# Two plain pairs ahead of the Strassen loop instead of three, an earlier norm matmul, early quadrants, and one address distance, in a two-layer encoder trunk

## The chip, the cores and the metric

The program runs on one NeuronCore of a Trainium2 chip. The metric is the time of one execution on the device in microseconds. Five engines work side by side and meet only at semaphores: TensorE (PE, with its weight loads as PEld), VectorE (DVE), ScalarE (ACT), GpSimd (POOL) and SyncE (SP), which issues the loads of the weights.

## The reference, cut to what matters

Two layers are computed on a sequence of 512 tokens of width 1024. Each layer is a half-weighted SwiGLU block, a mixer (attention in the even layer, a recurrence and attention in the odd one), and a second SwiGLU block. A last RMSNorm follows. There are thus four SwiGLU blocks, called FFN 0 to FFN 3 here in the order in which they run, and the change is inside them and in the norm ahead of the two mixers.

```
def rmsnorm(x, g):
    y = xf * lax.rsqrt(jnp.mean(xf * xf, axis=-1, keepdims=True) + RMS_EPS)
    return (y * g.astype(jnp.float32)).astype(x.dtype)

def swiglu(x, wg, wu, wd):
    return (jax.nn.silu(x @ wg) * (x @ wu)) @ wd
...
    for l in range(DEPTH):
        x = x + 0.5 * swiglu(rmsnorm(x, ffn1_norm[l]), ffn1_wg[l], ffn1_wu[l], ffn1_wd[l])
        h = rmsnorm(x, mix_norm[l])
...
        x = x + 0.5 * swiglu(rmsnorm(x, ffn2_norm[l]), ffn2_wg[l], ffn2_wu[l], ffn2_wd[l])
    return rmsnorm(x, final_norm)
```

All is in float32. The width of an FFN is 2816.

## The kernel before

**Three matmuls for one.** A float32 factor is split into a high part (rounded to the matmul's format by ACT) and the rest (DVE). `three` (L367 to L369) adds high by high, high by low and low by high. So there are `wh` and `wl` for the weights, `xgh` and `xgl` for the input, `tmh` and `tml` for sums of parts of it.

**Units and pairs.** Weights arrive as units of 128 by 2048 in `raw`, which like `wh` and `wl` has two halves. The 22 column tiles of an FFN are 11 pairs, and each pair has one gate unit and one up unit. Ahead of each FFN the input is multiplied by its gain only; the factor of the norm, `rB`, is applied later. It comes from the squares of the input: ACT squares, POOL adds eight squares up in `acc` (L454), a matmul with ones sums over the partitions (`norm_pe`, L458), ACT takes the root, DVE the reciprocal into `rB` (L469).

**Plain pairs.** The first `NS` pairs multiply the whole input, 96 matmuls of 512 columns each (two units, two tiles, eight blocks, three products). DVE multiplies the gate by `rB` into `tg` (L992), ACT takes the Silu into `sg`, POOL multiplies it by `rB` (L1043), and DVE multiplies that by the up part (L1011). Meanwhile DVE makes what the loop needs: the normed input `xn` (`normed`, L980), four differences of its quadrants (`right_sums`, L695) with their low parts (`sums_lo`, L708), the sums of the first weight unit (`left_sum`, L612) with low parts (`left_lo`, L594), and the low parts of three quadrants (`right_lo`, L721). Those three quadrants are written over `xgh` and `xgl`, so they wait until PE has read the plain input for the last time.

**The Strassen loop.** The other pairs take 14 products of half size for 16 (`STEPS`, 7 for each of two units), 168 matmuls of 256 columns a pass. Six products read the three quadrants, eight read the four differences. ACT and DVE split the left factors five or six products ahead. The first pass (`r` = 0) is written out; the rest is a loop of each engine. After it come 11 units of the down projection, and the sums into `x`.

**Places in memory.** The starts of the buffers are chosen by small pads (`tm_phase`, `ash_phase`). Counted within 256 bytes, the start of a moving tile lies 0 bytes from the start of its weight tile in the plain pairs and the down projection, 64 bytes in the products of the three quadrants, and 192 in those of the four differences.

**What sets the order.** Each engine's program is written out by hand, and an engine runs it in that order: a wait holds up all that is behind it on that engine. SP loads unit c once the low part of unit c-2 is done.

Of the kernel before, what the change touches and what calls it, by code (L numbers as in the profile page):

```python
# [49 lines left out]
NS = 3  # L50
# [14 lines left out]
def build_trunk(nc, xT, units, gains, consts, colvec, lamvec, rpb, ident_d, perm_d, rope_a, rope_d, masks_d, last_gain, out):  # L65
    ctx = ExitStack()
    with ctx:
# [38 lines left out]
        mc = sb("mc", [P, 2, 3, HALF], F32, ffn_mem)  # L106
        sb("ash_phase", [P, 16], F32, ffn_mem)
# [272 lines left out]
        def block_T2(pe, dsts, c, wait_x, step=256, m_step=P):  # L380

            s = c % 2
            for k in range(KD):
# [13 lines left out]
                if wait_x is None and k == KD // 2 - 1:  # L397
                    mm.then_inc(xg_free, 1)

# [75 lines left out]
        def ffn_up_pe(pe, f, B, n, p):  # L475
# [35 lines left out]
        def right(b, k):  # L511
# [4 lines left out]
            return right_tiles(xgh, i)[:, k, :], right_tiles(xgl, i)[:, k, :]  # L516
# [17 lines left out]
        def prod_pe(pe, f, B, r, j):  # L534
# [51 lines left out]
        def left_lo(dve, f, B, r, j):  # L586
# [5 lines left out]
            else:  # L592
                dve.wait_ge(s_hi, left_count(f, r, j) - (3 if first and j < 4 else 0))
# [3 lines left out]
        def left_sum(dve, f, B, r, x_, i):  # L597
# [8 lines left out]
            if x_:  # L606
                dve.wait_ge(s_lo, left_count(f, r, (4, 2, 3, 5)[i]) - (3 if first and i in (1, 2) else 0))
# [89 lines left out]
        def right_part(i):  # L697

            rows, cols = ((slice(0, 4), slice(0, HALF)), (slice(4, 8), slice(0, HALF)), (slice(4, 8), slice(HALF, SEQ)))[i]
            return right_tiles(xgh, i), right_tiles(xgl, i), xn[:, rows, cols]  # L700
# [9 lines left out]
        def right_hi(act, f, B, i):  # L710
            if i == 0:
                act.wait_ge(xg_free, f + 1)
            else:
                act.wait_ge(w_half, 2 * (B + 2 * NS))
# [3 lines left out]
        def right_lo(dve, f, i):  # L718
            dve.wait_ge(s_hi, (7 + 12 * RP) * f + 9 + i)
# [219 lines left out]
        def ffn_act(act, f, B, n, last):  # L939
            for p in range(NS):  # L940
                if B or p:
                    split_hi(act, B + 2 * p + 1)
                if p == 0:
                    norm_act(act, n, 4)
                for m in range(2):
# [4 lines left out]
                if p == 1:  # L950
                    for t in range(4):
                        sums_hi(act, f, t)
            for j in range(4):
                left_hi(act, f, B, 0, j)
            right_hi(act, f, B, 0)
            right_hi(act, f, B, 1)
            right_hi(act, f, B, 2)
# [20 lines left out]
        def ffn_dve(dve, f, B, n, last):  # L978
# [7 lines left out]
            dve.wait_ge(rstd, n + 1)  # L986
            for p in range(NS):
# [5 lines left out]
                if p < NS - 1 and B + p:  # L993
                    split_lo(dve, B + 2 * p + 2)
                if p == 0:
                    for k in range(4):
# [1762 lines left out]
```

## Time and profile before

| | us |
|---|---|
| median of 3 runs | 1906.36 (1903.53 to 1907.53) |
| the profiled execution | 1905.84 |
| its span, from the first instruction to the last | 1904.0 |
| PE busy in it | 1870.8 |
| DVE busy | 1308.3 |
| ACT busy | 920.9 |
| POOL busy | 222.8 |

The profiled execution lies 0.5 us under the median of the runs. Of its own time 1.84 us lies outside the span. A matmul's end is modelled and matmuls overlap in the profile, so how long a stream of them takes is read from starts and not from busy times.

### The profile page before, as it was taken

The page shows a single profiled execution, that of the slowest core. Times are in us where ns is not written, and L with a number is a line of the kernel's source. Part 1 is how long each engine was busy: PE and PEld are TensorE (multiplying, and loading weights), DVE is VectorE, ACT ScalarE, POOL GpSimd, SP SyncE. Part 2 cuts the span into 40 slices and gives each one's busy share as a digit, 9 for nine tenths or more (in the row PEclk, how much of TensorE's full clock was granted, in tenths as well). Part 3 has the DMA queues.
Part 4 walks back from the last instruction along what each step waited for, and adds up shares of the span by engine and source line. Part 5 has one row for each costly group of instructions (what it writes and reads, how often), then busy time and mean ns, then how long its engine had stood idle before and what let it go on. Part 6 is the DMA issues. An engine that isn't in the chain of part 4 may idle for free.

```text
span 1904.0 us, 31629 instructions
## 1 busy us (share of the span) xinstructions
PE 1870.8 (98%) x11410; PEld 1647.6 (87%) x11410; DVE 1308.3 (69%) x1921; ACT 920.9 (48%) x1589; POOL 222.8 (12%) x205
## 2 busy tenths in 40 slices
PE   8999999999999999999999999999999999999998
PEld 7899988778888889998888999888776788999887
DVE  7899843567556678984367989535796677989434
ACT  4555532427556445552343555334487543555323
POOL 0100000210233210000021000002146221000002
PEclk9999999999999999999999999999999999999999
DMA  5133332222211223233222233322321022332321
GB/s 179 68 111 110 110 110 93 99 89 54 92 45 45 97 79 112 88 116 128 88 88 89 89 115 105 133 88 89 118 72 45 23 70 85 111 110 91 130 101 65
DMA packets 36718, 177.72 MB, mean 93 GB/s; under 512 B 12560, under 2 KB 14096, under 8 KB 16160
## 3 DMA queue, kind: packets, MB, share of 16 engines
q1 hardware_dynamic: 34496, 173.24, 26.6%
q10 hardware_dynamic: 1952, 2.85, 0.5%
q8 instruction: 50, 0.82, 0.2%
q0 software_dynamic: 192, 0.59, 0.1%
q14 instruction: 28, 0.23, 0.0%
HBM read 174.56 MB, written 2.10 MB: 93 GB/s over the span
## 4 chain that ended last, share of the span: by engine, by line
PE 91%; DVE 4%; ACT 2%; issue 1%; DMA 1%; POOL 0%; ACTq 0%; POOLq 0%; DVEq 0%
PE ps L367 29%; PE ps L369 28%; PE ps L368 28%; PE ps L1702 1%; DVE wl L295 1%; ACT wh L291 1%; PE ps L1725 1%; PE ps L1234 1%; PE ps L1306 1%; DMA raw<-in_units 1%; DVE u L2515 0%; PE ps L1433 0%; PE ps L1296 0%; PE ps L1216 0%; DVE xgl L420 0%
## 5 line engine op out<-in xcount | busy, mean ns | idle before, releaser
L367 PE MATMUL ps<-xgh,wh 128*128 128x256 f32 (+1 forms) x1472 | 494.1, 336 | 8.9 <-DVE xgl L721 4.0
L369 PE MATMUL ps<-xgh,wl 128*128 128x256 f32 (+1 forms) x1472 | 488.7, 332 | 0.0
L368 PE MATMUL ps<-xgl,wh 128*128 128x256 f32 (+1 forms) x1472 | 488.7, 332 | 0.0
L295 DVE TENSOR_TENSOR wl<-raw,wh 128x2048 fp32r<-128x2048 f32 (+1 forms) x92 | 212.6, 2311 | 338.9 <-ACT wh L291 338.7
L368 PE MATMUL ps<-tml,wh 128*128 128x256 f32 (+1 forms) x1344 | 411.1, 306 | 0.0
L369 PE MATMUL ps<-tmh,wl 128*128 128x256 f32 (+1 forms) x1344 | 411.0, 306 | 0.0
L367 PE MATMUL ps<-tmh,wh 128*128 128x256 f32 (+1 forms) x1344 | 410.8, 306 | 0.0
L291 ACT ACTIVATE wh<-raw 128x2048 fp32r<-128x2048 f32 (+1 forms) x92 | 174.7, 1898 | 345.1 <-PE ps L369 343.9
L367 PEld LDWEIGHTS ps<-xgh,wh 128*128 128x128 f32 x1472 | 276.4, 188 | 41.9 <-issue 5.5
L368 PEld LDWEIGHTS ps<-xgl,wh 128*128 128x128 f32 x1472 | 276.1, 188 | 29.2 <-issue 2.2
L369 PEld LDWEIGHTS ps<-xgh,wl 128*128 128x128 f32 x1472 | 276.4, 188 | 27.7
L369 PEld LDWEIGHTS ps<-tmh,wl 128*128 128x128 f32 x1344 | 255.1, 190 | 12.5
L367 PEld LDWEIGHTS ps<-tmh,wh 128*128 128x128 f32 x1344 | 252.4, 188 | 12.4
L368 PEld LDWEIGHTS ps<-tml,wh 128*128 128x128 f32 x1344 | 252.2, 188 | 12.5
L594 DVE TENSOR_TENSOR wl<-ws,wh 128x512 fp32r<-128x512 f32 x256 | 175.1, 685 | 22.6 <-ACT wh L583 22.6
L583 ACT ACTIVATE wh<-ws 128x512 fp32r<-128x512 f32 x256 | 157.0, 625 | 34.2 <-PE ps L369 18.8
L618 ACT ACTIVATE mc<-ps 128x256 f32<-128x256 f32 x192 | 73.4, 382 | 195.6 <-PE ps L369 195.6
L454 POOL TENSOR_TENSOR acc<-acc,sqt 128x512 f32<-128x512 f32 x35 | 52.4, 1497 | 922.1 <-ACT sqt L443 918.2
L367 PE MATMUL ps<-ash,wh 128*128 128x512 f32 (+1 forms) x400 | 153.2, 383 | 1.6 <-DVE wl L295 1.6
L369 PE MATMUL ps<-ash,wl 128*128 128x512 f32 (+1 forms) x400 | 152.3, 381 | 0.0
L368 PE MATMUL ps<-asl,wh 128*128 128x512 f32 (+1 forms) x400 | 152.2, 381 | 0.0
L594 DVE TENSOR_TENSOR wl<-raw,wh 128x512 fp32r<-128x512 f32 x192 | 131.2, 685 | 0.0
(318 smaller groups left out, 2660.8 us busy)
## 6 DMA issues: line engine op xcount, KB each, us to landing
raw<-in_units SPq DMA_DIRECT2D x160, 1024.0 KB, 4.9
out<-xg SPq DMA_DIRECT2D x4, 512.0 KB, 2.6
relb<-in_rpb SPq DMA_DIRECT2D x64, 24.0 KB, 2.1
x<-in_xT ACTq DMA_DIRECT2D x2, 512.0 KB, 7.0
x<-in_xT SPq DMA_DIRECT2D x2, 512.0 KB, 7.7
raw<-in_units SPq DMA_DIRECT2D x2, 256.0 KB, 5.5
raw<-in_units ACTq DMA_DIRECT2D x2, 256.0 KB, 9.6
xg<-in_last_gain ACTq DMA_DIRECT2D x1, 512.0 KB, 3.5
```

Of the source, the lines that this page charges most:

```text
L291: nc.scalar.activation(wh[:, c % 2, 0:n], raw[:, c % 2, 0:n], ACT.Copy).then_inc(w_hi, 1)
L295: nc.vector.tensor_tensor(wl[:, c % 2, 0:n], raw[:, c % 2, 0:n], wh[:, c % 2, 0:n].bitcast(F32), ALU.subtract).then_inc(w_lo, 1)
L367: nc.tensor.matmul(dst, lh, rh, start=first, stop=False, skip_group_check=onto)
L368: nc.tensor.matmul(dst, lh, rl, start=False, stop=False, skip_group_check=onto)
L369: return nc.tensor.matmul(dst, ll, rh, start=False, stop=last, skip_group_check=onto)
L454: nc.gpsimd.tensor_tensor(acc[:, :], acc[:, :], sqt[:, b % 2, :], ALU.add).then_inc(sq_sum, 1)
L583: ins = nc.scalar.activation(slot(wh, B, j), operand(B, j), ACT.Copy)
L594: ins = nc.vector.tensor_tensor(slot(wl, B, j), operand(B, j), slot(wh, B, j).bitcast(F32), ALU.subtract)
L618: nc.scalar.activation(mc[:, x_, (A11, S2, S1).index(a), :], ps[:, 4 * x_, 0:HALF], ACT.Copy).then_inc(s_copy, 1)
L1234: mm = nc.tensor.matmul(ps[:, b + m, :], qb[r, a, t * P:(t + 1) * P], kb[r, a, :], start=s == 0, stop=s == 2)
L1306: mm = nc.tensor.matmul(ps[:, 6 + u % 2, 0:P], aT_of(aT, u)[:, k, :], va[:, k, a * P:(a + 1) * P], start=k == 0, stop=k == TT - 1)
L1702: mm = nc.tensor.matmul(ps[:, mla_bank(i) + t, :], q[:, t * P:(t + 1) * P], k, start=half == 0 and s == 0, stop=half == 1 and s == 2)
```

## The change

`NS` goes from 3 to 2, so two pairs are plain and nine run through the Strassen products. Four things go with it. The norm's matmul with ones stands inside the first unit, behind its fifth of eight blocks, in FFN 1 to 3 and ahead of both mixers (`block_T2(..., norm)`); FFN 0 keeps its place. DVE makes all eight blocks of `xn` directly behind the reciprocal. The quadrants B21 and B22 get buffers of their own, `bqh` and `bql`, and are split before the plain input is free; only B11 still goes over `xgh` and `xgl`. B11 now lies 192 bytes behind the start (48 elements, before 16), and by the sizes ahead of them the new buffers lie at 192 as well: all moving tiles of the loop are at one distance from the weights.

```
-NS = 3
+NS = 2
...
+        bqh = sb("bqh", [P, 2, 4, HALF], F32R, ffn_mem)
+        bql = sb("bql", [P, 2, 4, HALF], F32R, ffn_mem)
...
                 if wait_x is None and k == KD // 2 - 1:
                     mm.then_inc(xg_free, 1)
+                if norm and k == KD // 2:
+                    norm_pe(pe, norm, 4)
...
             if p == 0:
-                block_T2(pe, (ps[:, 0, :], ps[:, 1, :]), c0, 8 * n, P, 1024)
-                if n:
-                    norm_pe(pe, n, 4)
+                block_T2(pe, (ps[:, 0, :], ps[:, 1, :]), c0, 8 * n, P, 1024, n)
...
-        def right_tiles(buf, i):
-
-            o = 16 + (0, 8, 4)[i] * HALF
-            return buf[:, :, :].rearrange("p k s -> p (k s)")[:, o:o + 4 * HALF].rearrange("p (k n) -> p k n", k=4)
+        def right_tiles(i):
+
+            if i:
+                return bqh[:, i - 1], bql[:, i - 1]
+            return tuple(m[:, :, :].rearrange("p k s -> p (k s)")[:, 48:48 + 4 * HALF].rearrange("p (k n) -> p k n", k=4)
+                         for m in (xgh, xgl))
...
             elif first and j < 2:
-                pe.wait_ge(s_lo, (7 + 12 * RP) * f + 9 + j)
+                pe.wait_ge(s_lo, (7 + 12 * RP) * f + 11)
...
                 if p == 0:
                     norm_act(act, n, 4)
+                else:
+                    for t in range(4):
+                        sums_hi(act, f, t)
+                    right_hi(act, f, 1)
+                    right_hi(act, f, 2)
...
             dve.wait_ge(rstd, n + 1)
+            for k in range(KD):
+                normed(k)
             for p in range(NS):
...
-            block_T2(pe, (ps[:, 0, :], ps[:, 1, :]), BO, 32)
-            norm_pe(pe, 4, 4)
+            block_T2(pe, (ps[:, 0, :], ps[:, 1, :]), BO, 32, norm=4)
```

The order of DVE's work in an FFN decides when PE may go on, so it is shown in full. These are DVE's rows of FFN 1 before, from the reciprocal to the low part of B11 (`a` is the buffer that holds `xn`, the differences and the products of gate and up; `ws` the sums of a weight unit).

```order
L469 RECIPROCAL rB<-sqt 128x512
L992 TENSOR_TENSOR tg<-ps,rB 128x512 x2
L295 TENSOR_TENSOR wl<-raw,wh 128x2048
L980 SCALAR_TENSOR_TENSOR a<-x,gain,rB 128x512 x4
L1011 TENSOR_TENSOR a<-ps,sg 128x512 x2
L295 TENSOR_TENSOR wl<-raw,wh 128x2048
L980 SCALAR_TENSOR_TENSOR a<-x,gain,rB 128x512 x4
L992 TENSOR_TENSOR tg<-ps,rB 128x512 x2
L295 TENSOR_TENSOR wl<-raw,wh 128x2048
L695 TENSOR_TENSOR a<-a 128x1024 x4
L708 TENSOR_TENSOR tml<-a,tmh 128x1024 x4
L1011 TENSOR_TENSOR a<-ps,sg 128x512 x2
```

In that listing three more rows on `tg`, `ws` and `wl` and then the three rows on `xgl` follow in the third pair. These are DVE's rows of FFN 1 in the changed kernel, from the reciprocal to the sums of the first weight unit of the loop.

```order
L473 RECIPROCAL rB<-sqt 128x512
L983 SCALAR_TENSOR_TENSOR a<-x,gain,rB 128x512 x8
L997 TENSOR_TENSOR tg<-ps,rB 128x512 x2
L297 TENSOR_TENSOR wl<-raw,wh 128x2048
L700 TENSOR_TENSOR a<-a 128x1024 x4
L1013 TENSOR_TENSOR a<-ps,sg 128x512 x2
L297 TENSOR_TENSOR wl<-raw,wh 128x2048
L713 TENSOR_TENSOR tml<-a,tmh 128x1024 x4
L997 TENSOR_TENSOR tg<-ps,rB 128x512 x2
L724 TENSOR_TENSOR bql<-a,bqh 128x1024 x2
L617 TENSOR_TENSOR ws<-raw 128x512
```

All eight rows that make `xn` have moved ahead of the first `tg`, the differences and their low parts stand in the first pair instead of the second, and the low parts of B21 and B22 ahead of the sums `ws` instead of behind the last pair. In FFN 0 the same rows stand without the two of `wl` that the start has already made.

## Rows read from the trace of the kernel before

**Rows 1.** The profile's page: the span and PE's busy time.

```profile
span 1904.0 us, 31629 instructions
PE 1870.8 (98%) x11410; PEld 1647.6 (87%) x11410; DVE 1308.3 (69%) x1921; ACT 920.9 (48%) x1589; POOL 222.8 (12%) x205
```

**Rows 2.** Timeline of PE in FFN 1: start us, us, instruction, releaser of a wait.

```profile
658.01 0.39 PE L367 MATMUL ps<-xgh,wh 128*128 128x512 f32 x1
...
679.77 0.39 PE L367 MATMUL ps<-xgh,wh 128*128 128x512 f32 x1
...
722.59 0.28 PE L367 MATMUL ps<-xgh,wh 128*128 128x256 f32 x1
...
742.37 0.28 PE L367 MATMUL ps<-xgh,wh 128*128 128x256 f32 x1
```

**Rows 3.** Timeline of PE in FFN 2: the first matmuls of two passes.

```profile
1087.84 0.28 PE L367 MATMUL ps<-xgh,wh 128*128 128x256 f32 x1
...
1107.22 0.28 PE L367 MATMUL ps<-xgh,wh 128*128 128x256 f32 x1
```

**Rows 4.** Timeline of PE, second product of the first pass: FFN 0, then FFN 1.

```profile
81.97 0.28 PE L368 MATMUL ps<-xgl,wh 128*128 128x256 f32 x1
...
83.22 0.28 PE L367 MATMUL ps<-tmh,wh 128*128 128x256 f32 x1
...
702.83 0.28 PE L369 MATMUL ps<-xgh,wl 128*128 128x256 f32 x1
704.11 0.39 PE L367 MATMUL ps<-xgh,wh 128*128 128x256 f32 x1 [1.00 <-DVE xgl L721]
```

**Rows 5.** Timeline of PE and DVE in FFN 0, end of the first pair.

```profile
35.53 0.47 PE L367 MATMUL ps<-xgh,wh 128*128 128x512 f32 x1 [1.52 <-DVE tg L992]
...
35.30 4.82 DVE L980 SCALAR_TENSOR_TENSOR a<-x,gain,rB 128x512 f32<-128x512 f32 x4
```

**Rows 6.** Timeline of DVE in FFN 1, from the reciprocal's end to the low part of B11.

```profile
651.39 1.29 DVE L992 TENSOR_TENSOR tg<-ps,rB 128x512 f32<-128x512 f32 x2
655.20 2.41 DVE L295 TENSOR_TENSOR wl<-raw,wh 128x2048 fp32r<-128x2048 f32 x1 [2.51 <-ACT wh L291]
657.53 2.73 DVE L980 SCALAR_TENSOR_TENSOR a<-x,gain,rB 128x512 f32<-128x512 f32 x4
...
674.50 4.75 DVE L695 TENSOR_TENSOR a<-a 128x1024 f32<-128x1024 f32 x4
679.16 4.62 DVE L708 TENSOR_TENSOR tml<-a,tmh 128x1024 fp32r<-128x1024 f32 x4
683.71 1.28 DVE L1011 TENSOR_TENSOR a<-ps,sg 128x512 f32<-128x512 f32 x2
...
691.46 0.68 DVE L612 TENSOR_TENSOR ws<-raw 128x512 f32<-128x512 f32 x1
...
692.79 1.79 DVE L612 TENSOR_TENSOR ws<-raw 128x512 f32<-128x512 f32 x1
...
697.63 1.22 DVE L721 TENSOR_TENSOR xgl<-a,xgh 128x1024 fp32r<-128x1024 f32 x1
```

**Rows 7.** Timeline, the norm: PE in FFN 1 and 2 and the even mixer, POOL's sums.

```profile
642.15 0.39 PE L367 MATMUL ps<-xgh,wh 128*128 128x512 f32 x1
...
988.23 0.39 PE L367 MATMUL ps<-xgh,wh 128*128 128x512 f32 x1
...
371.59 0.47 PE L367 MATMUL ps<-xgh,wh 128*128 128x512 f32 x1 [0.64 <-DVE wl L295]
...
632.80 5.61 POOL L454 TENSOR_TENSOR acc<-acc,sqt 128x512 f32<-128x512 f32 x4 [4.11 <-ACT sqt L443]
...
978.15 11.70 POOL L454 TENSOR_TENSOR acc<-acc,sqt 128x512 f32<-128x512 f32 x7 [284.12 <-ACT sqt L443]
```

**Rows 8.** A long wait of PE in the odd mixer, and a stretch behind it (columns: stretch, us, busy of PE, PEld, DVE, ACT, POOL, granted clock, DMA share, GB/s).

```profile
1377.43 0.47 PE L367 MATMUL ps<-uh,wh 128*128 128x512 f32 x1 [3.65 <-ACT iu L2283]
...
1379.00:1382.00 3.00, 3.00 (x9) 2.35 (x8) 3.00 (x2) 1.66 (x4) 2.18 (x2) 0.50 0.67 279
```

More of the change, by code:

```diff
@@ L378, in block_T, with block_T2 @@
             return mm
-        def block_T2(pe, dsts, c, wait_x, step=256, m_step=P):
+        def block_T2(pe, dsts, c, wait_x, step=256, m_step=P, norm=None):
             s = c % 2
@@ L592, in left_lo @@
             else:
-                dve.wait_ge(s_hi, left_count(f, r, j) - (3 if first and j < 4 else 0))
+                dve.wait_ge(s_hi, left_count(f, r, j) - (1 if first and j < 4 else 0))
             ins = nc.vector.tensor_tensor(slot(wl, B, j), operand(B, j), slot(wh, B, j).bitcast(F32), ALU.subtract)
@@ L606, in left_sum @@
             if x_:
-                dve.wait_ge(s_lo, left_count(f, r, (4, 2, 3, 5)[i]) - (3 if first and i in (1, 2) else 0))
+                dve.wait_ge(s_lo, left_count(f, r, (4, 2, 3, 5)[i]) - (1 if first and i in (1, 2) else 0))
             elif not first:
@@ L699, in right_part @@
             rows, cols = ((slice(0, 4), slice(0, HALF)), (slice(4, 8), slice(0, HALF)), (slice(4, 8), slice(HALF, SEQ)))[i]
-            return right_tiles(xgh, i), right_tiles(xgl, i), xn[:, rows, cols]
+            return *right_tiles(i), xn[:, rows, cols]
         def sums_hi(act, f, t):
@@ L949, in ffn_act @@
                     split_hi(act, B + 2 * p + 2)
[L950 to L952 removed]
             for j in range(4):
                 left_hi(act, f, B, 0, j)
[L955 to L957 removed]
+            right_hi(act, f, 0)
             left_hi(act, f, B, 0, 4)
@@ L992, in ffn_dve @@
                     nc.vector.tensor_tensor(tg[:, m, :], ps[:, m, :], rB[:, :], ALU.mult).then_inc(tg_done, 1)
-                if p < NS - 1 and B + p:
-                    split_lo(dve, B + 2 * p + 2)
                 if p == 0:
-                    for k in range(4):
-                        normed(k)
-                if p == 1:
+                    if B:
+                        split_lo(dve, B + 2)
                     right_sums(dve, f)
-                    for t in range(4):
-                        sums_lo(dve, f, t)
-                if p == NS - 1:
+                else:
+                    right_lo(dve, f, 1)
+                    right_lo(dve, f, 2)
                     for i in range(4):
@@ L1012, in ffn_dve @@
                                             ALU.mult).then_inc(a32_done, 1)
-                if p < NS - 1:
-                    split_lo(dve, B + 2 * p + 3)
                 if p == 0:
-                    for k in range(4, KD):
-                        normed(k)
-            right_lo(dve, f, 1)
-            right_lo(dve, f, 2)
+                    split_lo(dve, B + 3)
+                    for t in range(4):
+                        sums_lo(dve, f, t)
             left_lo(dve, f, B, 0, 4)
```

12 lines of the change are left out of this document (5 added, 7 removed).

## The prediction

> **What bounds the kernel now.** I read the profile's page first, then the timeline of PE with the starts of its matmuls, then the timelines of DVE, POOL and ACT around each of PE's waits. The reader should see in the page that PE is busy for 1870.8 of 1904.0 us [rows 1]: time comes only from fewer or closer matmuls, and each wait of PE counts in full. In PE's timeline, a plain pair of FFN 1 takes 679.77 - 658.01 = 21.76 us, which is 96 matmuls of 0.2267 us, and a pass of the loop 742.37 - 722.59 = 19.78 us, 168 matmuls of 117.7 ns [rows 2]. FFN 2 is different: its pass takes 19.38 us [rows 3], though the instructions are the same. The 0.40 us fall on the 96 matmuls of the four differences, 4.2 ns each, so these run there at about 113.5 ns and those of the quadrants at 117.7 as elsewhere. There are two cadences, a short and a long one.
>
> **Fewer plain pairs.** Each FFN replaces 21.76 us by 19.78 [rows 2], which gives 4 x 1.98 = 7.9 us. I count all loops at the long cadence first and treat cadences at the end; that takes away what FFN 2 has now, 7 x 0.40 and some 0.2 in its first pass, so +3.0 us.
>
> **Early quadrants.** Before, the second product waits for the low part of B21, which can be made only once the last plain matmul has read `xgh`: 704.11 - 702.83 less one matmul is 1.16 us [rows 4], and all four FFNs show it. With buffers of their own the wait goes: -4.6 us.
>
> **DVE ahead of the second pair.** What is late next is DVE. All eight `normed` now stand ahead of the first `tg`, at 2.73 / 4 = 0.68 us each [rows 6], 5.4 us. In FFN 0 nothing pays for it, since the norm stays where it was and PE already waits there for `tg`, until 35.53 [rows 5]: +5.4 us. In FFN 1 to 3 the norm starts 18 matmuls earlier, 4.1 us, so the reciprocal ends at 647.3 instead of 651.4 and `tg` starts at 652.7. The split of the next gate unit follows 3.8 us behind `tg` (ACT's two Silus and its split lie between) and takes 2.4 [rows 6], so it ends at 658.9, and PE, free at 658.01 [rows 2], waits 0.9 us. The sum is 5.4 + 3 x 0.9 = +8.1 us.
>
> **DVE ahead of the loop.** Then DVE must do in one pair what it did in two, and the first product waits for its last piece, the low part of B11. From the split on: four differences 4.66, two products 1.3, the next split 2.3, four low parts 4.55, two `tg` 1.3, two quadrants 2.4, `ws` and `wl` of the first unit 5.1 (697.63 - 691.46 less 1.1 for a blocked operation), B11 1.2 [rows 6]. With 0.08 of overlap between groups this is 22.4 us against 21.8 of the pair on PE, so PE waits at least 0.6 us in each FFN. It is more where POOL works at the same time: `normed` x4 took 4.82 us in FFN 0 under two POOL operations [rows 5] and 2.73 in FFN 1 without [rows 6], 1.05 us for each. POOL's two products on `sg` come right behind `tg`, where DVE now goes on to the quadrants and `ws`, so I take both as blocking: 2.7 us in FFN 1 to 3. In FFN 0 the first pair's two meet the differences as well: 4.8 us. The sum is 3 x 2.7 + 4.8 = +12.9, with a lower end of 4 x 0.6 = 2.4 if nothing is blocked. Once product 0 starts, DVE is no further behind than now, because the two quadrants that followed it are done.
>
> **The earlier norm.** The matmul with ones needs POOL's sum. In FFN 2 POOL ends at 978.15 + 11.70 = 989.85 and PE reaches the new place at 988.23 [rows 7], so PE waits 1.7 us with the release. FFN 3 and the odd mixer stand alike. In FFN 1 the sum is done at 638.4, ahead of 642.15, and nothing is lost. In the even mixer PE already waits 0.6 us behind the norm, until 371.59, for a split that does not depend on it [rows 7], so 1.1 are left. Together +6.2 us. DVE's chain moves with PE there, so the 0.9 above stays.
>
> **The clock.** After a wait of 3.65 us the granted clock fell to 0.50, the 1.2 GHz level, for the 3 us from 1379.00 on [rows 8], which costs 1.5 us. Both waits of FFN 0 are longer (5.4 and 4.8). The first is covered, since PE waits for DVE again; for the second I take 0.8, between 0 and 1.5.
>
> **Sum at the long cadence.** -7.9 + 3.0 - 4.6 + 8.1 + 12.9 + 6.2 + 0.8 = +18.5, on the profiled execution's 1905.84: 1924.3 us. This execution lies 0.5 us under the median of the runs, and I leave that in the range.
>
> **One address distance.** Where does the cadence come from? In FFN 0 the second product (quadrant, 64 bytes) starts again after its wait and runs 11 matmuls in 83.22 - 81.97 us, 113.6 ns each [rows 4]: the short cadence. The next products, at 192, are long, and so is the rest of FFN 0. FFN 2 holds the short cadence for whole passes, but only at 192 [rows 3]. So both distances can run short, a restart after a wait chooses, and a step between distances can end it. After the change no step is left within the loop: what product 0 starts with, after its new wait, can last for nine passes. A loop that runs short saves 168 x 4.2 ns = 0.70 us a pass, 6.3 us an FFN. With four loops short the time is 1899.1, with three 1905.4, with two 1911.7, with none 1924.3.
>
> The Trainium skill, page "SBUF — State Buffer", section "Who interferes with whom", says that TensorE's two read ports, for moving data and for weights, are independent and that TensorE never waits on another reader. By that rule the distance between the two tiles would mean nothing, and this part of the change would give back none of the 18.5 us. The two cadences of one instruction stream in the trace speak against it, but do not say that the distance is the reason.
>
> **The likeliest.** Three or four short loops: 1902 us, the middle of the two. I choose this over two of four because nothing in the trace leaves the short cadence without a wait or a change of distance, so a loop that enters late still stays. Chance 0.50. Its own range is 1895 to 1908.
>
> **Rivals.**
> - *Two loops short, each by its restart.* 1911.7 us. For it: of the four restarts at the second product, FFN 0 is short [rows 4] and FFN 1 goes on at the long cadence of its passes [rows 2]. Against it: these restarts are at 64. Chance 0.18. It turns into the likeliest with one more short loop.
> - *The distance does nothing, slower than before.* The cadence comes from something else, FFN 2 keeps its advantage of 3.0 and the rest stay long: 1924.3 - 3.0 = 1921 us. For it: three of four FFNs run long now, also in the products at 192. Against it: FFN 0's change of cadence falls on a change of distance. This, with no or one short loop, has a chance of 0.20. It decides as soon as fewer than two loops are short.
> - *DVE is not late.* If POOL's operations do not meet DVE's (0.6 for each first product), 10.5 us fall away: with two short loops 1901 us, with four 1889. For it: POOL's row is short and ACT stands between. Against it: the one `ws` operation at 692.79 took 1.79 us under POOL [rows 6]. Chance 0.12.
>
> **How the numbers follow.** A measurement of this kernel can tell about 0.2% (3.8 us) from no change. Of the likeliest, four loops (0.28) end faster and three (0.22) about half and half between same and faster; two loops split between same and slower; the third case is slower; the last is mostly faster. That gives faster 0.42, same 0.26, slower 0.32. The range 1892 to 1920 leaves out the ends with all loops long, and those with four short and DVE in time.
>
> **What the changed profile would show.** Passes of 19.04 to 19.1 us in the loops that are short and 19.78 in the others, with no pass at 19.38. No wait at the second product, but one for `xgl` at the first, of 0.6 to 2.7 us (4.8 in FFN 0). PE waiting for `tg` in FFN 0 until about 40.9, and for `wl` at the second pair of FFN 1 to 3. Waits of 1.7 us ahead of the norm matmul in FFN 2, FFN 3 and the odd mixer, none in FFN 1. The prediction is wrong if the loops are all long, if a third cadence appears, or if DVE reaches B11 before PE does.

## The result, and the profile after

The changed kernel takes 1918.32 us (median of 6 runs, 1913.20 to 1919.93) against 1905.76 us before (6 runs beside it): ratio 1.0059, 95% interval 1.0044 to 1.0075. This ratio and those below are estimated from the fast runs of both kernels and are not the quotient of two medians. The changed kernel is 0.6% slower, where 1902 us and faster was forecast. Its profiled execution took 1919.08 us.

The profile's page has the span and PE's busy time, against [rows 1]:

```profile
span 1917.3 us, 32770 instructions
PE 1865.4 (97%) x11698; PEld 1652.1 (86%) x11698; DVE 1351.2 (70%) x2025; ACT 944.8 (49%) x1661; POOL 224.7 (12%) x197
```

PE is busy 5.4 us less and the span is 13.3 us longer. To find where the time went, I cut PE's timeline in each FFN at the first product, at the first matmul behind the last product, and at the end of the down projection. The table leaves out the down projections (119.6 us each in both kernels) and what follows the last of them (the same within 0.1 us). Predicted is the sum of the prediction's terms for the stretch, with all four loops short (1899.1 us).

| stretch | before | after | change | predicted |
|---|---|---|---|---|
| start to the first product of FFN 0 | 79.17 | 66.87 | -12.3 | -10.8 |
| even mixer, opening of FFN 1 | 342.71 | 329.67 | -13.0 | -17.1 |
| opening of FFN 2 | 66.41 | 50.22 | -16.2 | -16.5 |
| odd mixer, opening of FFN 3 | 288.13 | 273.38 | -14.8 | -14.8 |
| loop of FFN 0 | 160.06 | 175.38 | +15.3 | +12.3 |
| loop of FFN 1 | 160.09 | 177.01 | +16.9 | +12.3 |
| loop of FFN 2 | 157.25 | 177.04 | +19.8 | +15.3 |
| loop of FFN 3 | 160.09 | 177.56 | +17.5 | +12.3 |

Three of the four openings are within 0.3 us of the prediction or better; the other has the slow stretch told of below, and all four together are 2.9 us over. The loops are 17.3 us over. PE's timeline of FFN 1 has the first matmuls of four passes, from the second on (start us, us, instruction), against [rows 2]:

```profile
710.67 0.28 PE L369 MATMUL ps<-xgh,wh 128*128 128x256 f32 x1
...
729.71 0.28 PE L369 MATMUL ps<-xgh,wh 128*128 128x256 f32 x1
...
749.27 0.28 PE L369 MATMUL ps<-xgh,wh 128*128 128x256 f32 x1
...
769.06 0.28 PE L369 MATMUL ps<-xgh,wh 128*128 128x256 f32 x1
```

The passes take 19.04, 19.56 and 19.79 us. All four FFNs show the same: every loop starts at the short cadence, in all 14 products (113.3 ns a matmul; in FFN 2 and 3 once the slow clock told of below has ended), and turns to the long one for the rest at product 8 of pass 4 (counted from 0) in FFN 0, 2 in FFN 1, 5 in FFN 2 and 4 in FFN 3. What happens at product 8 is read in PE, ACT and DVE in pass 2 of FFN 2, the first of that loop with a stop there:

```profile
1088.91 0.28 PE L371 MATMUL ps<-tmh,wl 128*128 128x256 f32 x1
1089.11 0.39 PE L369 MATMUL ps<-tmh,wh 128*128 128x256 f32 x1
1089.33 0.28 PE L370 MATMUL ps<-tml,wh 128*128 128x256 f32 x1
...
1087.63 0.63 ACT L629 ACTIVATE sg<-tg 128x512 f32<-128x512 f32 x1 [1.59 <-DVE tg L644]
1088.17 0.61 ACT L588 ACTIVATE wh<-ws 128x512 fp32r<-128x512 f32 x1
1088.69 0.36 ACT L623 ACTIVATE mc<-ps 128x256 f32<-128x256 f32 x1
...
1087.10 0.42 DVE L644 TENSOR_TENSOR tg<-ps,mc 128x256 f32<-128x256 f32 x1
```

Product 8 adds to the bank of product 6, so PE waits for ACT's copy of product 6 (`copy_act`, L623). The copy ends at 1089.05 and PE goes on 0.06 us later, after a stop of 0.09 us and a slow first matmul. The copy is late because the first Silu of the pass stands ahead of it on ACT, and that waits 1.59 us for DVE's sum of product 5. The stop is small; what it does is restart PE, and after the first (FFN 1), third or fourth such restart the stream runs at 117.8 ns and stays there. In FFN 0 the copy ends 0.15 us ahead of product 8 and costs passes 2 and 3 only 0.03 us each, but pass 4 turns at product 8 all the same.

In the long passes before, the same copy was in time. ACT's copy and PE's product 8 in a pass of FFN 1 before:

```profile
732.87 0.37 ACT L618 ACTIVATE mc<-ps 128x256 f32<-128x256 f32 x1
...
733.89 0.28 PE L367 MATMUL ps<-tmh,wh 128*128 128x256 f32 x1
```

The margin is 733.89 - 733.24 = 0.65 us there. In the changed kernel it is 0.58, 0.36 and 0.05 us in passes 0 to 2 of FFN 1: at the short pace PE gains on ACT and DVE by 0.2 to 0.3 us a pass until it meets the copy.

The openings, in PE's, DVE's and POOL's timelines (FFN 0, FFN 1, FFN 2's norm matmul, DVE and POOL of FFN 1), against [rows 4 to 7]:

```profile
40.77 0.77 PE L369 MATMUL ps<-xgh,wh 128*128 128x512 f32 x1 [6.82 <-DVE tg L997]
...
667.17 0.50 PE L369 MATMUL ps<-xgh,wh 128*128 128x512 f32 x1 [0.69 <-DVE wl L297]
...
688.83 0.39 PE L371 MATMUL ps<-xgh,wl 128*128 128x512 f32 x1
691.51 0.39 PE L369 MATMUL ps<-xgh,wh 128*128 128x256 f32 x1 [2.29 <-DVE xgl L724]
...
997.04 1.12 PE L462 MATMUL ps<-acc,ones 128*128 128x512 f32 x2 [1.75 <-POOL acc L458]
...
683.82 1.67 DVE L617 TENSOR_TENSOR ws<-ws,raw 128x512 f32<-128x512 f32 x1
685.41 1.78 DVE L617 TENSOR_TENSOR ws<-raw 128x512 f32<-128x512 f32 x1
...
681.06 5.58 POOL L1042 TENSOR_TENSOR sg<-sg,rB 128x512 f32<-128x512 f32 x2 [16.09 <-ACT sg L955]
```

The waits that were foretold are there: `tg` in FFN 0, `wl` at the second pair of FFN 1 to 3, B11's low part (`xgl`) at the first product, POOL's sum at the norm. The clock, in stretches of FFN 0, the even mixer and FFN 2 (columns as in [rows 8]):

```profile
42.50:45.00 2.50, 2.50 (x7) 1.94 (x7) 2.47 (x3) 2.48 (x3) 2.50 (x1) 0.50 0.00 0
562.00:566.00 4.00, 4.00 (x19) 3.46 (x17) 0.63 (x2) 3.04 (x8) 2.50 (x4) 0.50 0.00 0
1038.40:1042.00 3.60, 3.60 (x18) 3.60 (x19) 2.96 (x5) 1.00 (x3) 0.00 (x0) 0.54 0.00 0
```

It stood at 1.2 GHz behind the wait of FFN 0, but also behind the waits of 2.45 us at the first products of FFN 2 and 3, where matmuls of 256 columns started 213 ns apart for 3 us: 1.6 us in each. The stretch in the even mixer cost 4.3 us; the instructions there are those of before, and the other kernels below lose between nothing and 3.1 us at the same place, so this is not put down to the change.

### The profile page after: what moved, and what is told of

It is laid out like the page before. It is cut to its first block, busy times and chain, and to the rows that moved or that the text cites. A ratio compares the mean times of both kernels' runs of the same rounds, so it can differ in the third digit from the quotient of the medians.

```text
span 1917.3 us, 32770 instructions
## 1 busy us (share of the span) xinstructions
PE 1865.4 (97%) x11698; PEld 1652.1 (86%) x11698; DVE 1351.2 (70%) x2025; ACT 944.8 (49%) x1661; POOL 224.7 (12%) x197
## 4 chain that ended last, share of the span: by engine, by line
PE 81%; DVE 12%; ACT 3%; issue 2%; POOL 2%; DMA 1%; ACTq 0%; POOLq 0%; DVEq 0%
PE ps L369 26%; PE ps L371 25%; PE ps L370 25%; DVE wl L297 2%; ACT wh L293 2%; PE ps L1701 1%; POOL acc L458 1%; DVE a L983 1%; DVE tml L713 1%; DVE ws L617 1%; PE ps L1724 1%; PE ps L1233 1%; DVE rB L473 1%; PE ps L1305 1%; DMA raw<-in_units 1%
## 5 line engine op out<-in xcount | busy, mean ns | idle before, releaser
L369 PE MATMUL ps<-tmh,wh 128*128 128x256 f32 (+1 forms) x1472 | 446.4, 303 | 0.0
L369 PE MATMUL ps<-xgh,wh 128*128 128x512 f32 (+1 forms) x864 | 312.1, 361 | 21.6 <-DVE xgl L724 8.8
L371 PE MATMUL ps<-xgh,wl 128*128 128x512 f32 (+1 forms) x864 | 306.3, 355 | 0.0
L370 PE MATMUL ps<-xgl,wh 128*128 128x512 f32 (+1 forms) x864 | 306.1, 354 | 0.0
L369 PEld LDWEIGHTS ps<-xgh,wh 128*128 128x128 f32 x864 | 163.5, 189 | 51.2 <-DVE xgl L724 10.5
L623 ACT ACTIVATE mc<-ps 128x256 f32<-128x256 f32 x216 | 82.4, 382 | 230.1 <-PE ps L371 230.1
L370 PEld LDWEIGHTS ps<-xgl,wh 128*128 128x128 f32 x864 | 163.7, 189 | 24.4 <-issue 2.4
L371 PEld LDWEIGHTS ps<-xgh,wl 128*128 128x128 f32 x864 | 164.2, 190 | 22.9
L369 PE MATMUL ps<-bqh,wh 128*128 128x256 f32 x576 | 161.2, 280 | 0.0
L370 PE MATMUL ps<-bql,wh 128*128 128x256 f32 x576 | 161.1, 280 | 0.0
L371 PE MATMUL ps<-bqh,wl 128*128 128x256 f32 x576 | 161.1, 280 | 0.0
```

The lines of the kernel that those rows point to most:

```text
L369: nc.tensor.matmul(dst, lh, rh, start=first, stop=False, skip_group_check=onto)
L370: nc.tensor.matmul(dst, lh, rl, start=False, stop=False, skip_group_check=onto)
L371: return nc.tensor.matmul(dst, ll, rh, start=False, stop=last, skip_group_check=onto)
L623: nc.scalar.activation(mc[:, x_, (A11, S2, S1).index(a), :], ps[:, 4 * x_, 0:HALF], ACT.Copy).then_inc(s_copy, 1)
```

## The experiments

Theory A: one distance lets a loop run short, and a wait of PE ends it; in the changed kernel this is the wait for the copy of product 6, behind the Silu. Rival B: the distance does nothing, and a cadence won at the entry fades by itself. Each kernel is compared with runs of the kernel before on the same chip, whose median lay between 1904.04 and 1907.42 us. What is read in a trace holds for the one profiled execution of each kernel.

**The distance undone.** B11 and the two new buffers go back to 64 bytes.

```
+        sb("bq_phase", [P, 32], F32, ffn_mem)
         bqh = sb("bqh", [P, 2, 4, HALF], F32R, ffn_mem)
...
-        sb("ash_phase", [P, 16], F32, ffn_mem)
+        sb("ash_phase", [P, 48], F32, ffn_mem)
...
-            return tuple(m[:, :, :].rearrange("p k s -> p (k s)")[:, 48:48 + 4 * HALF].rearrange("p (k n) -> p k n", k=4)
+            return tuple(m[:, :, :].rearrange("p k s -> p (k s)")[:, 16:16 + 4 * HALF].rearrange("p (k n) -> p k n", k=4)
```

> The changed kernel with one part undone: the three quadrants start 64 bytes behind their weight tiles again (B11 at 16 elements, a pad ahead of the two new buffers), the four differences stay at 192. Theory A (the one distance gives the short cadence): no whole pass at 19.04 us; passes of 19.78, perhaps 19.39 in one FFN. The changed kernel's loops now save 11 us against all-long passes, so about 1929 us, or 1926 if one FFN keeps short differences. Rival B (the distance does nothing, the wait at the loop's first product gives the short cadence and it fades by itself): first passes at 19.04 as in the changed kernel, and 1918 us.

1925.84 us (4 runs), ratio 1.0114 (1.0098 to 1.0129). In the profiled execution (1918.76, the fastest of the four) no pass takes 19.04 us: FFN 0 and 1 run at 19.79, FFN 2 and 3 at 19.39, with 113.3 ns in the differences and 117.8 in the quadrants. So B falls: the stops at the entry are like those of the changed kernel (1.7 to 2.6 us), and without the one distance they give no short pass.

**The Silu behind the copy.** One line of ACT's order in the loop of the changed kernel:

```
-                if j == 5:
+                if j == 6:
                     silu_act(act, f, r, 0)
```

> The changed kernel with one line of ACT's order altered: in each pass the first Silu stands behind the copy of product 6 and no longer ahead of it. Theory A (the short cadence lasts until a wait; the wait at product 8, which needs that copy, ends it): no wait at product 8, all 36 passes but the last of each FFN at 19.04 us, which saves 3.4, 5.0, 3.4 and 3.9 us in FFN 0 to 3, together 15.7: about 1902.6 us. Rival B (the cadence fades by itself after some passes): passes turn to 19.79 as before and the time stays at 1918 us. If something else is late next, passes between 19.04 and 19.79 with a wait at another product.

1905.43 us (12 runs, 1897.86 to 1915.79), ratio 1.0008 (0.9988 to 1.0027). PE and ACT in the second pass of FFN 1:

```profile
706.41 0.28 PE L369 MATMUL ps<-xgh,wh 128*128 128x256 f32 x1
...
725.45 0.28 PE L369 MATMUL ps<-xgh,wh 128*128 128x256 f32 x1
...
716.13 0.38 ACT L623 ACTIVATE mc<-ps 128x256 f32<-128x256 f32 x1 [1.29 <-PE ps L371]
716.41 0.62 ACT L629 ACTIVATE sg<-tg 128x512 f32<-128x512 f32 x1
```

The copy now waits only for PE. In the profiled execution (1901.28) all 28 passes between the first and the last of each FFN take 19.04 us, the margin at product 8 is 0.78 us in each of 36 passes, and the loops take 173.8, 172.2, 172.2 and 173.6 us against the predicted 172.4. The 12.9 us between the medians of the two kernels go with this one line. The other executions, up to 1915.79 us, have no profile; whether a loop of theirs starts long is not known.

**The distance alone, and with the Silu moved, on three plain pairs.** Two kernels: the kernel before with 48 for 16 in `right_tiles`, and the same with the edit above.

> The kernel before with one part of the change alone: the three quadrants start 48 elements into their buffers and not 16, so all moving tiles of the loop lie at 192 bytes; three plain pairs and their order of work stay. Theory A: passes of 19.04 us behind the restart at the second product, then the wait at product 8 and the long cadence after some passes, as in the changed kernel: 6 to 10 us saved, about 1898 us. Rival B (the distance does nothing): passes of 19.79 in FFN 0, 1 and 3 and of 19.39 in FFN 2 as before, 1906 us.

1908.98 us (12 runs), ratio 1.0016 (1.0004 to 1.0028). PE and ACT in the first pass of FFN 0:

```profile
91.08 0.28 PE L369 MATMUL ps<-tmh,wl 128*128 128x256 f32 x1
91.44 0.35 PE L367 MATMUL ps<-tmh,wh 128*128 128x256 f32 x1
...
90.93 0.36 ACT L618 ACTIVATE mc<-ps 128x256 f32<-128x256 f32 x1
```

FFN 0, 1 and 3 start short behind the wait at the second product, stop 0.25 us at product 8 in the very first pass, and are long from there on. FFN 2 starts long and so loses the 19.39 of before. The distance alone, with the Silu in its old place, is worth nothing; my 6 to 10 us were too much.

> The kernel before with the one distance and with the first Silu of a pass behind the copy of product 6: three plain pairs, late quadrants and the late norm stay. Theory A: all passes but the last of each FFN at 19.04 us; against before that is 5.9 us in each of FFN 0, 1 and 3 and 3.0 in FFN 2, together 20.7: about 1885 us, faster than both kernels. Rival B: 1906 us.

1894.48 us (6 runs, 1885.20 to 1900.20), ratio 0.9940 (0.9917 to 0.9964). Passes of FFN 0 and of FFN 1:

```profile
99.41 0.28 PE L367 MATMUL ps<-xgh,wh 128*128 128x256 f32 x1
...
118.45 0.28 PE L367 MATMUL ps<-xgh,wh 128*128 128x256 f32 x1
...
718.32 0.28 PE L367 MATMUL ps<-xgh,wh 128*128 128x256 f32 x1
...
738.11 0.28 PE L367 MATMUL ps<-xgh,wh 128*128 128x256 f32 x1
```

FFN 0 and 2 run at 19.04 us from the restart to the end, FFN 1 and 3 at 19.79 from the restart to the end. One instruction stream has both cadences, and which one a loop takes changes at the restart. Where FFN 0 stopped at product 8 and turned long without the moved Silu, it stays short to its end with it. The fastest run, 1885.2, is what four short loops were expected to give.

**Early quadrants.** The kernel before with `bqh` and `bql`, once at 64 bytes and without other edits, once with the one distance and the Silu moved.

> The kernel before with the early quadrants alone: B21 and B22 in buffers of their own and split ahead of the sums of the first weight unit, both still 64 bytes behind their weight tiles; three plain pairs, late norm, distances and ACT's order as before. The prediction's term (the wait of 1.16 us at the second product of each FFN goes): 4 x 1.16 = 4.6 us, about 1901.5 us against 1906. Rival (the wait moves: the two quadrants, 2.4 us of DVE, now stand ahead of the first product): a wait of up to 2.4 us at the first product and 1906 us or more.

1906.39 us (12 runs), ratio 0.9998 (0.9988 to 1.0008). The wait is gone and no other takes its place: the first pass takes 19.79 instead of 21.05 us in FFN 1. But FFN 2 now runs at 19.79 throughout, its loop 158.82 against 157.25 us: with the wait went the restart behind which it had had its short differences. In its profiled execution (1906.83) a slow stretch in the even mixer took another 3.1 us.

> Three plain pairs with all that helped so far: the one distance, the first Silu of a pass behind the copy of product 6, and the early quadrants; norm and normed blocks as before. Theory C (a loop keeps the cadence in which it starts, and without a wait at its entry it goes on in the short cadence of the plain pairs): all loops at 19.04 us a pass, no wait at the first two products, 1906 - 20.7 - 4.6 = about 1880 us. Rival D (the cadence is drawn anew at every wait, and in any case at the change from the plain pairs to the loop, as in two of the four loops of the earlier run with three plain pairs): one to three loops at 19.79, 6 us more for each: 1886 to 1898 us.

1906.54 us (12 runs), ratio 1.0000 (0.9990 to 1.0010). FFN 1's first and second pass:

```profile
703.69 0.28 PE L369 MATMUL ps<-xgh,wh 128*128 128x256 f32 x1
...
723.48 0.28 PE L369 MATMUL ps<-xgh,wh 128*128 128x256 f32 x1
```

No wait at the entry, and all 32 passes at 19.79 us or, the last ones, above. Theory C falls, and so does D in its numbers: without a stop at the entry, no loop is short.

**A wait put in.** The same kernel with a wait of PE at the first product for DVE's product of gate and up, which PE does not need yet; first for one of the two, then for both:

```
             if first and j == 0:
                 pe.wait_ge(tg_done, 2 * NS * (f + 1))
+                pe.wait_ge(a32_done, 22 * f + 2 * NS - 1)
```

> The kernel with three plain pairs, one distance, Silu behind the copy and early quadrants, in which all loops ran long, with one wait more: the first product of an FFN also waits for DVE's first product of the last plain pair (gate times up), which ends about 0.9 us behind PE's last plain matmul. Theory G (with one distance both cadences can run; a loop that PE enters without a stop runs long, and a restart from a wait turns most loops to the short one): a wait of 0.9 us at each loop's first product, and three or four loops at 19.04 us a pass: 1906.5 + 4 x 0.9 - 6.0 x 3 to 4, which is 1886 to 1892 us, faster than the run before it although PE waits more. Rival (the short cadence comes from something else in the order of two plain pairs): all loops at 19.79 and 1910 us.

1905.94 us (12 runs, 1889.25 to 1909.94), ratio 0.9973 (0.9953 to 0.9993). FFN 1 and FFN 2:

```profile
704.40 0.36 PE L369 MATMUL ps<-xgh,wh 128*128 128x256 f32 x1 [0.20 <-DVE a L1019]
...
724.26 0.28 PE L369 MATMUL ps<-xgh,wh 128*128 128x256 f32 x1
...
1049.65 0.36 PE L369 MATMUL ps<-xgh,wh 128*128 128x256 f32 x1 [0.20 <-DVE a L1019]
...
1068.79 0.28 PE L369 MATMUL ps<-xgh,wh 128*128 128x256 f32 x1
```

The same stop of 0.36 us is followed by a long loop in FFN 0 and 1 and by a short one, 19.04 us a pass, in FFN 2 and 3. Two loops that were long without this useless wait are short behind it; theory G's direction holds and its "three or four" does not.

> The kernel with three plain pairs in which PE waits at the loop's first product, with the longer wait: for both of DVE's products of the last plain pair and not for the first alone. The wait becomes about 1.0 us instead of 0.36. Theory J (a longer stop makes the short cadence sure): all four loops at 19.04 us a pass and executions close together, 1906.5 + 4 x 1.0 - 4 x 6.0 = about 1886.5 us, faster than 1891.65. Rival K (each restart is a draw, whatever the wait): two or three loops short, 1893 to 1899 us with executions 10 us and more apart.

1905.91 us (12 runs, 1893.89 to 1913.62), ratio 0.9994 (0.9973 to 1.0015). The stop is 1.04 us, and one loop of four is short. Theory J falls; a longer stop does not make it sure.

**Other distances.** The changed kernel with the Silu moved and all pads taken out (0 bytes), and the kernel with three plain pairs and no wait at the entry with 64, 128, 160 and 224 bytes for 192 (`tm_phase`, `ash_phase` and the offset of B11 set to match).

> The changed kernel with the Silu behind the copy, with the pads removed, so that all moving tiles of the loop start 0 bytes from their weight tiles within 256, like those of the plain pairs, and no longer 192. Theory E (that the loop has one distance throughout is what matters, not which one): passes of 19.04 us and 1905 us as with 192. Rival F (192 itself gives the short cadence): passes of 19.79 us or longer, 36 x 0.75 = 27 us more, 1932 us or above.

1939.88 us (4 runs), ratio 1.0161 (1.0143 to 1.0180). All loops run at 20.16 us a pass, 120.0 ns a matmul, behind waits at the entry as long as those at 192. Theory E falls: one distance is not enough, it has to be the right one.

> The kernel with three plain pairs, Silu behind the copy and early quadrants, in which PE enters the loops without a wait, with all moving tiles of the loop 64 bytes from their weight tiles and no longer 192. Theory H (the cadence without a restart depends on the distance, and some distance runs short by itself): passes of 19.04 us at one of 64, 128, 160 and 224, which gives 1906.5 - 4 x 6.0 = 1882 us. Rival (every distance but 0 has both cadences, and a loop entered without a stop runs long): passes of 19.79 us and 1906 us.

> As the run above, with all moving tiles 128 bytes from their weight tiles. Theory H: passes of 19.04 us and 1882 us at one of the four distances. Rival: passes of 19.79 us and 1906 us.

> As the run above, with all moving tiles 160 bytes from their weight tiles. Theory H: passes of 19.04 us and 1882 us at one of the four distances. Rival: passes of 19.79 us and 1906 us.

> As the run above, with all moving tiles 224 bytes from their weight tiles. Theory H: passes of 19.04 us and 1882 us at one of the four distances. Rival: passes of 19.79 us and 1906 us, or of 20.16 us and 1918 us as at 0 bytes.

| bytes | us, median | ratio (95%) | ns a matmul in the loops |
|---|---|---|---|
| 64 | 1905.61 (10 runs) | 1.0004 (0.9987 to 1.0020) | 117.8 |
| 128 | 1920.23 (5) | 1.0079 (1.0051 to 1.0107) | 120.0 |
| 160 | 1911.19 (10) | 1.0037 (1.0022 to 1.0051) | 118.6 |
| 224 | 1910.85 (10) | 1.0025 (1.0010 to 1.0040) | 118.3 |

Theory H falls: none of these distances runs short without a stop. The distance does set the pace of a loop entered without one, and 128 costs as much as 0.

**The opening: order of DVE, POOL beside it, place of the norm.** Three edits on the changed kernel with the Silu moved (1905.43 us).

```
-            for k in range(KD):
+            for k in range(KD if f else 0):
                 normed(k)
...
                         split_lo(dve, B + 2)
+                    for k in range(0 if f else KD):
+                        normed(k)
                     right_sums(dve, f)
```

> The changed kernel with the Silu behind the copy of product 6, and in FFN 0 alone the eight normed blocks behind the first products tg instead of ahead of them. The prediction's term (5.4 us of DVE's work ahead of tg hold PE up in FFN 0): PE waits 1.7 us at the second pair of FFN 0 instead of 7.0, and the slow matmuls behind that wait (about 2.2 us) are gone: 7 us less than the same kernel without this, about 1898 us. Rival (DVE's work is only shifted): the wait comes back at the first product of FFN 0, which then waits 7 us instead of 2.5, and the time stays at 1905 us.

1910.19 us (12 runs, 1899.56 to 1923.86), ratio to the kernel before 1.0026 (1.0005 to 1.0046). FFN 0:

```profile
35.40 0.47 PE L369 MATMUL ps<-xgh,wh 128*128 128x512 f32 x1 [1.50 <-DVE tg L997]
...
50.76 0.79 PE L369 MATMUL ps<-xgh,wh 128*128 128x512 f32 x1 [4.24 <-DVE wl L297]
...
67.07 0.39 PE L369 MATMUL ps<-xgh,wh 128*128 128x256 f32 x1 [2.73 <-DVE xgl L724]
```

The wait for `tg` is short again, and 4.4 us come back one unit later, at the split of the last unit; the first product starts at 67.07 as in the kernel without this edit (67.05). The rival is right in its sum, though the wait comes back at the split and not at the first product: from the reciprocal on FFN 0 goes at DVE's pace, and an order that serves one wait feeds another. The median says nothing on this edit: in the profiled execution (1921.60) FFN 1 to 3, which it does not touch, ran long.

The second edit leaves 8 of 512 columns of POOL's product:

```
-                nc.gpsimd.tensor_tensor(sg[:, m % 2, :], sg[:, m % 2, :], rB[:, :], ALU.mult).then_inc(s2_done, 1)
+                nc.gpsimd.tensor_tensor(sg[:, m % 2, 0:8], sg[:, m % 2, 0:8], rB[:, 0:8], ALU.mult).then_inc(s2_done, 1)
```

> The changed kernel with the Silu behind the copy of product 6, in which POOL multiplies only 8 of the 512 columns of sg by rB (so the product of gate and up lacks the norm's factor in the others). It takes POOL's work from beside DVE's and nothing else. The prediction's term (POOL's two operations block DVE for 1.05 us each ahead of the loop): the wait at the first product falls from 2.45 to about 0.4 us in FFN 1 to 3, the clock no longer falls there, 1905 - 8 - 3 = about 1894 us. Rival (POOL's operations don't block DVE, DVE's own row is longer than predicted): waits of 2.45 us and 1905 us.

1903.49 us (5 runs, 1899.14 to 1909.69), ratio 0.9962 (0.9944 to 0.9981). FFN 1:

```profile
688.47 0.39 PE L369 MATMUL ps<-xgh,wh 128*128 128x256 f32 x1 [0.22 <-DVE xgl L724]
...
682.86 0.69 DVE L617 TENSOR_TENSOR ws<-ws,raw 128x512 f32<-128x512 f32 x1
683.47 0.68 DVE L617 TENSOR_TENSOR ws<-raw 128x512 f32<-128x512 f32 x1
```

The two sums that took 1.67 and 1.78 us take 0.69 and 0.68, and the stop at the first product is 0.39 us instead of 2.45. That is the prediction's 1.05 us for each POOL operation, and somewhat less than its lower end of 0.6 for the pair without them. The time gains less than expected, and in the profiled execution (1909.69, the slowest of the five) three loops ran long: FFN 0 enters without a stop, FFN 2 and 3 with the short one.

The third edit moves the norm's matmul of FFN 1 to 3 behind its unit again.

> The changed kernel with the Silu behind the copy, and in FFN 1 to 3 the norm's matmul behind the first unit again (the mixers keep it early). By the prediction DVE's chain moves with PE: the waits of 1.7 us ahead of the norm matmul in FFN 2 and 3 go, but the reciprocal comes later, 4.1 us against PE in FFN 1 and 2.4 in FFN 2 and 3, and the wait at the second pair grows by as much: 4.1 + 2 x 0.7 = 5.5 us more, with slow matmuls behind the longer waits perhaps 8, so 1911 to 1914 us. Rival (the early norm only adds waits): 3.3 us less, about 1902 us.

1918.97 us (10 runs, 1905.18 to 1933.25), ratio 1.0051 (1.0023 to 1.0078). FFN 1, second pair:

```profile
673.24 0.79 PE L369 MATMUL ps<-xgh,wh 128*128 128x512 f32 x1 [4.72 <-DVE wl L297]
```

The stop there is 4.88 us in FFN 1 to 3 instead of 0.85 to 0.98. In FFN 1 this is the 4.0 us by which the chain starts later; in FFN 2 and 3 3.9 us come in for the 1.6 to 1.9 saved at the norm, more than the 2.4 expected. So the earlier norm paid for its wait. Between the profiled executions (1928.11 against 1901.28) the openings of FFN 1 to 3 lose 8.8 us in all, though their stops at the first product are 6.0 us shorter, and the loops lose 18.1, with three of four at the long cadence.

**What beats both.** On the changed kernel with the Silu moved, ACT and DVE split B11 directly behind the first left factor; the fourth product's factor comes after it and is needed 4 us later (the waits that count these pieces are set to match and are left out here):

```
             for j in range(4):
                 left_hi(act, f, B, 0, j)
-            right_hi(act, f, 0)
+                if j == 0:
+                    right_hi(act, f, 0)
...
                     for j in range(4):
                         left_lo(dve, f, B, 0, j)
-                    right_lo(dve, f, 0)
+                        if j == 0:
+                            right_lo(dve, f, 0)
```

> The changed kernel with the Silu behind the copy and B11 split behind the first left factor, without the two other edits of the best kernel so far (normed blocks of FFN 0, norm of the mixers). The prediction's term on B11 (DVE's pieces ahead of it hold PE up): waits of 0.7 to 1.1 us at the first products instead of 2.1 to 2.5, no slow matmuls behind them, and the norm waits of the mixers back: 1891.65 + 1.1 + 1.7 = about 1894.5 us, with all loops short. Rival (B11 alone does little): 1905 us as without it.

1897.47 us (7 runs, 1889.37 to 1900.12), ratio 0.9942 (0.9921 to 0.9962). In the profiled execution (1891.92) the stops at the first products are 0.46 to 0.68 us, no slow matmuls follow, and all four loops are short, 172.16 us each. Four of the seven executions lie at 1897 to 1900 us and have no profile.

The last kernel has this edit, the moved blocks of FFN 0 and the norm of the two mixers behind its unit; "the run above" in its expectation is the kernel with the moved blocks.

> The kernel of the run above with two more edits: ACT and DVE split B11 directly behind the first left factor and no longer behind the fourth, so that product 0 waits for two pieces and not for five; and the norm matmul of the two mixers stands behind its unit again. Theory: the wait at the first product shrinks by three low parts of about 0.65 us, 1.9 us in each FFN, the clock no longer falls behind it (1.5 us in about two FFNs), and the mixers give back 2.8 us: 1898 - 7.6 - 3 - 2.8 = about 1885 us. Rival (the shorter wait is followed by others at products 1 to 3, since DVE's work is the same): waits of 0.6 us at the next products, about 1893 us. If a loop starts at the long cadence, 6.7 us more for each.

1891.65 us (6 runs, 1889.81 to 1895.94), ratio 0.9932 (0.9914 to 0.9951): the fastest median here, 0.7% under the kernel before. Its page and the entry of FFN 1:

```profile
span 1889.6 us, 32771 instructions
...
683.34 0.38 PE L369 MATMUL ps<-xgh,wh 128*128 128x256 f32 x1 [0.51 <-DVE xgl L722]
...
702.50 0.28 PE L369 MATMUL ps<-xgh,wh 128*128 128x256 f32 x1
```

Its median stays 7 us above my figure. In the profiled execution all four loops are short, FFN 0 keeps its DVE-bound opening (a stop of 4.4 us at 46 us and the slow matmuls behind it) and the even mixer loses 3.1 us to a slow stretch.

## Why the prediction was wrong

**Steps that held.** The plain pairs, the waits of DVE and the norm: the openings of FFN 2 and FFN 3 with their mixer come out at -16.2 and -14.8 us, predicted -16.5 and -14.8. One by one: `tg` in FFN 0 until 40.77 (about 40.9); the second pair 0.85 to 0.98 us (0.9); the first product of FFN 1 to 3 2.45 us (2.7); the norm 1.9, 1.6 and 1.6 us in FFN 2, 3 and the odd mixer (1.7), 1.6 less 0.6 in the even one (1.1), none in FFN 1. The wait at the second product is gone. The rival "DVE is not late" falls with these rows and with the run without POOL. The Trainium skill, page "SBUF — State Buffer", section "Who interferes with whom", says that a DVE instruction with two inputs in SBUF contends with a GpSimd instruction that reads SBUF; the 1.67 us against 0.69 agree.

**Terms of the wrong size.** The first product of FFN 0 waits 2.06 us and not 4.8, for two reasons: 2.3 us of slow matmuls behind the first wait lie inside what DVE needs anyway, and DVE was 0.5 us earlier. The clock was counted in FFN 0 alone, by a wait of 3.65 us; it fell behind waits of 2.45 us in FFN 2 and 3 (1.6 us each) though not in FFN 1.

**The step that failed.** "What product 0 starts with, after its new wait, can last for nine passes": I looked for what could end the short cadence and found no wait and no change of distance in the loop. All four loops did start short. But the loop that has no wait at 19.79 us a pass has one at 19.04: in the passes of 19.79 us before, the copy of product 6 is 0.49 to 0.66 us ahead of its reader, and PE takes that up within two passes. The four loops lost 14 us to it against the prediction's sum, beside the 3.3 of the slow clock. I took the loop's other engines at the pace of before. That this wait is the cause, not a fading, is shown by the one moved line (36 passes, no wait, no fall) and again by the two kernels with three plain pairs.

The trace of before had a stop at the same place, in the first pass of FFN 0. PE at product 8 and ACT there, before:

```profile
91.54 0.28 PE L369 MATMUL ps<-tmh,wl 128*128 128x256 f32 x1
91.65 0.35 PE L367 MATMUL ps<-tmh,wh 128*128 128x256 f32 x1
91.84 0.28 PE L368 MATMUL ps<-tml,wh 128*128 128x256 f32 x1
...
90.08 0.64 ACT L624 ACTIVATE sg<-tg 128x512 f32<-128x512 f32 x1 [1.51 <-DVE tg L639]
...
91.14 0.37 ACT L618 ACTIVATE mc<-ps 128x256 f32<-128x256 f32 x1
```

Product 7, at 192 bytes, still ran at 113.6 ns a matmul. Product 8 starts 0.14 us behind the end of the copy, its first matmul takes 0.07 us too long, and from there FFN 0 is long. The prediction has all products at 192 in FFN 0 as long and puts the turn down to a change of distance. FFN 2 speaks against that as well: it goes through the same changes of distance in every pass and is short again at 192 each time [rows 3].

**The distance.** That the place of the moving tiles matters is shown by the changed kernel with 64 for the quadrants, by the one with 0 throughout, and by the four others. The weights stayed where they were in all of them, so the runs do not tell the distance between the two tiles from the moving tile's own place within 256 bytes. The Trainium skill, page "SBUF — State Buffer", section "Who interferes with whom", has TensorE's two read ports as independent; by that rule, as the prediction puts it, the distance would mean nothing. Here the same matmuls took 113.3, 117.8 and 120.0 ns at different places, so the place does mean something, but whether by way of the two ports is not shown. What was missing in the prediction is that 192 bytes only allow the short cadence and that it came behind a stop: all five loops that were entered at 192 bytes without one ran long. The waits that the change put at the first product, counted as pure loss, were the stops behind which its loops started short.

**What stays open.** What a restart hangs on. (A stop is counted here as the time between two starts less the usual spacing.) Counted over the profiled executions at 192 bytes and full clock, the entry went to the short cadence in 13 of 14 loops behind stops of 0.46 to 2.9 us for B11 with two plain pairs, in 2 of 5 behind stops under 0.4 us there, in 5 of 8 behind 1.2 us at the second product, and in 3 of 8 behind the waits put in. Of eight loops whose clock fell at the entry, four came back short and four long. Why a stop for B11 is followed by short loops so often was not found, nor what makes one stop at product 8 end the short cadence and another not. Whether loops at 64, 128, 160 or 224 bytes throughout run short behind a stop was not tried; before, at 64, the second product of FFN 0 [rows 4] and of FFN 2 did so for 11 matmuls. No run moved the weights.

## What to carry to other kernels

A faster stream of one engine must be carried by the others: before a gain in PE's pace is counted, read in the trace how far ahead of PE each producer in the loop ends, and compare the least of these margins with what PE gains in a pass. A stop is not always its own length: here one of 0.09 us could cost 0.75 us in every later pass, and behind a useless one of 0.36 us two loops in four ran at the faster pace. When DVE is the bound of a stretch, moving its work within the stretch moves the wait; what shortens it is less work ahead of the piece that PE needs first.

## What the runs showed of the hardware

Matmuls of 256 columns with a weight load each ran at 113.3, 117.8, 118.3, 118.6 or 120.0 ns, steady for whole loops. Which of these was seen went with the distance of the moving tile's start from its weights' within 256 bytes, the weights unmoved: 120.0 at 0 and 128, 118.6 at 160, 118.3 at 224, 117.8 at 64, and 117.8 or 113.3 at 192 (at 64 and 192 mixed, both within one pass). At 192, in the steady short stream every matmul starts 113 or 114 ns after the last; in the long one every third weight load lasts 192 ns and not 188. A DVE subtraction of two 128x512 tiles took 1.67 and 1.78 us beside a POOL multiplication and 0.69 and 0.68 without it. The granted clock fell to the 1.2 GHz level behind waits of 2.45 us in some loops and not in others of the same kernel, and for as long as 9 us in the even mixer, in stretches of instructions that no edit had touched.
